# A mixture-of-experts layer whose work items shrink from 256 to 192 slots, with the hi and lo parts of the second block side by side in one stationary operand

## The diff under test

An item holds at most 192 slots: a first block of 128 rows, as before, and a second block of at most 64. In the second block the hi and the lo parts of the 64 rows stand side by side as one stationary operand of 128 columns, so that one product with `wh` and one with `wl` take the place of three. The lower 64 rows of the result then hold the hi rows and the upper 64 the lo rows: ScalarE copies the upper half out of PSUM (`fold`), and VectorE adds it to the lower half ahead of `clip` and in `out_dn`. The order of ScalarE's and VectorE's work in an item is also written anew as a loop over `s`; in it VectorE's `rest(i + 1, 1)` and ScalarE's `head(i + 1, 1)` stand ahead of `glu(i, nb, 3)` and `sigmoid(i, nb, 3)`. Gathers and transposes of the second block shrink to 64 rows, and the stores of an item are three. An expert with 193 to 256 tokens, one item before, needs two. The splits of `x` go by three parts instead of four. Left out below are counters of semaphores and the set-up.

```diff
-SLOTS = 2 * P
+SLOTS = P + P // 2
...
-        UNITS, KH = 12, KT // 2
+        UNITS, KH, HB = 12, KT // 2, SLOTS - P
...
-            xh = sbe("xh", [P, KT, SLOTS], f32r)
-            xl = sbe("xl", [P, KT, SLOTS], f32r)
-            ah = sbe("ah", [P, KT, SLOTS], f32r)
-            al = sbe("al", [P, KT, SLOTS], f32r)
+            xt = (sbe("xt0", [P, KT, 2, P], f32r), sbe("xt1", [P, KT, 2, HB], f32r))
+            at = (sbe("at0", [P, KT, 2, P], f32r), sbe("at1", [P, KT, 2, HB], f32r))
...
-            yb = sbe("yb", [P, 2, 512])
-            pick_q = sbe("pick_q", [P, 6, P], f32r)
+            low = sbe("low", [HB, 512])
+            yb = sbe("yb", [P, 2, 2, 512])
+            pick_q = sbe("pick_q", [P, 6, SLOTS], f32r)
...
+                if x < 2:
+                    return xt[0][:, 4 * x:4 * x + 4, :, :], PS[:, 6 + x, :].rearrange("p (k n) -> p k n", k=4)
+                return xt[1][:, :, :, :], PS[:, 6, :].rearrange("p (k n) -> p k n", k=KT)
...
+                cols = slice(0, 2 * P) if b == 0 else slice(2 * P, 2 * SLOTS)
+                return at[b][:, 2 * s:2 * s + 2, :, :], PS[:, 4 + s % 2, cols].rearrange("p (k n) -> p k n", k=2)
...
-                                for m, (x_, w_) in enumerate(((0, 0), (0, 1), (1, 0))):
-                                    ins = pe.matmul(PS[:, to + b, :], left[x_][:, k, b * P:(b + 1) * P],
-                                                    (wh, wl)[w_][:, u % NSPL, n, :],
-                                                    start=(k == 0 and m == 0), stop=False)
+                                if b == 0:
+                                    for x_, w_ in ((0, 0), (0, 1), (1, 0)):
+                                        ins = pe.matmul(PS[:, to, :], left[0][:, k, x_, :], (wh, wl)[w_][:, u % NSPL, n, :],
+                                                        start=(k == 0 and x_ == w_), stop=False)
+                                else:
+                                    for w_ in range(2):
+                                        ins = pe.matmul(PS[:, to + 1, :], left[1][:, k, :, :].rearrange("p m n -> p (m n)"), (wh, wl)[w_][:, u % NSPL, n, :],
+                                                        start=(k == 0 and w_ == 0), stop=False)
                             if kh == 1:
-                                ins = pe.matmul(PS[:, to + b, :], pick_q[:, q, :], bias[:, u // 8, :], start=False, stop=True)
+                                ins = pe.matmul(PS[:, to + b, :], pick_q[:, q, HB * b:HB * b + P], bias[:, u // 8, :],
+                                                start=False, stop=True)
...
+                    def cross(x):
+                        rows = slice(0, (P, P, HB)[x])
+                        for n in range((4, 4, KT)[x]):
+                            k = 4 * (x % 2) + n
+                            ins = pe.transpose(xparts(x)[1][:, n, :], xg[rows, x // 2, k * P:(k + 1) * P], ident[rows, rows])
...
-                        for b in range(nb):
+                        for b, rows in ((0, slice(0, P)), (1, slice(0, HB)))[:nb]:
                             for n in range(2):
-                                ins = pe.transpose(PS[:, 4 + s % 2, (2 * b + n) * P:(2 * b + n + 1) * P],
-                                                   av[:, b, n * P:(n + 1) * P], ident[:, :])
+                                ins = pe.transpose(aparts(s, b)[1][:, n, :],
+                                                   av[rows, b, n * P:(n + 1) * P], ident[rows, rows])
...
+                        for b in range(nb):
+                            to, bank_ = aparts(s, b)
+                            ins = act.activation(to[:, :, 0, :], bank_, ACT.Copy)
+                        ins.then_inc(e_ah, 1)
...
+                        if u in (1, 11):
+                            act.wait_ge(e_dn, 2 * i + (2 if u == 1 else 3))
+                        if nb == 2:
+                            act.wait_ge(e_used, used(i, u))
+                            act.activation(low[:, :], PS[P - HB:P, to + 1, :], ACT.Copy).then_inc(e_fo, 1)
+                        else:
+                            act.sem_inc(e_fo, 1)
...
-                            head(i, 6)
-                            head(i, 7)
-                            sigmoid(i, nb, 0)
-                            head(i, 8)
-                            a_head(i, nb, 0)
-                            head(i, 9)
-                            sigmoid(i, nb, 1)
-                            head(i, 10)
-                            a_head(i, nb, 1)
-                            head(i, 11)
-                            sigmoid(i, nb, 2)
-                            head(i + 1, 0)
-                            a_head(i, nb, 2)
-                            sigmoid(i, nb, 3)
-                            head(i + 1, 1)
+                            for s in range(4):
+                                head(i + (6 + 2 * s) // UNITS, (6 + 2 * s) % UNITS)
+                                if s >= 1:
+                                    a_head(i, nb, s - 1)
+                                fold(i, nb, 2 * s + 1, bank(nb, s))
+                                head(i + (7 + 2 * s) // UNITS, (7 + 2 * s) % UNITS)
+                                sigmoid(i, nb, s)
                             x_head(i + 1, 0)
                             x_head(i + 1, 1)
                             head(i + 1, 2)
                             a_head(i, nb, 3)
                             x_head(i + 1, 2)
-                            x_head(i + 1, 3)
                             head(i + 1, 3)
+                            fold(i, nb, 10, 0)
                             head(i + 1, 4)
+                            fold(i, nb, 11, 2)
                             head(i + 1, 5)
                         by_blocks(act, i, body)
...
+                        to, bank_ = xparts(x)
+                        dve.wait_ge(e_xh, 3 * i + x + 1)
+                        dve.tensor_tensor(to[:, :, 1, :], bank_, to[:, :, 0, :].bitcast(f32), ALU.subtract).then_inc(e_xl, 1)
...
+                        for b in range(nb):
+                            to, bank_ = aparts(s, b)
+                            ins = dve.tensor_tensor(to[:, :, 1, :], bank_, to[:, :, 0, :].bitcast(f32), ALU.subtract)
+                        ins.then_inc(e_al, 1)
...
                     def clip(i, nb, s):
-                        dve.wait_ge(e_used, used(i, 2 * s + 1))
+                        if nb == 2:
+                            both = PS[0:HB, bank(nb, s) + 1, :]
+                            dve.wait_ge(e_fo, 6 * i + s + 1)
+                            dve.tensor_tensor(both, both, low[:, :], ALU.add).then_inc(e_ad, 1)
+                            dve.wait_ge(e_ad, 4 * i + s + 1)
+                        else:
+                            dve.wait_ge(e_used, used(i, 2 * s + 1))
+                            dve.sem_inc(e_ad, 1)
                         dve.tensor_scalar(cl[:, 0:nb, :], halves(nb, s)[1], 8.0, -6.0, ALU.min, ALU.max).then_inc(e_cl, 1)
...
-                        if nb == 2 or d == 0:
-                            dve.wait_ge(e_yd, 32 * i + 16 * d + 16)
-                        dst = yb[:, :, :] if nb == 2 else yb[:, d:d + 1, :]
-                        dve.tensor_copy(dst, PS[:, 2 * d:2 * d + nb, :]).then_inc(e_dn, 1)
+                        if d == 0:
+                            dve.wait_ge(e_yd, 48 * i + 16)
+                        if nb == 2:
+                            dve.tensor_copy(yb[:, d, 0, :], PS[:, 2 * d, :])
+                            dve.wait_ge(e_fo, 6 * i + 5 + d)
+                            dve.tensor_tensor(yb[0:HB, d, 1, :], PS[0:HB, 2 * d + 1, :], low[:, :], ALU.add).then_inc(e_dn, 1)
+                        else:
+                            dve.tensor_copy(yb[:, d, 0, :], PS[:, 2 * d, :]).then_inc(e_dn, 1)
...
-                            rest(i, 6)
-                            clip(i, nb, 0)
-                            rest(i, 7)
-                            glu(i, nb, 0)
-                            rest(i, 8)
-                            clip(i, nb, 1)
-                            a_rest(i, nb, 0)
-                            rest(i, 9)
-                            glu(i, nb, 1)
-                            rest(i, 10)
-                            clip(i, nb, 2)
-                            a_rest(i, nb, 1)
-                            rest(i, 11)
-                            glu(i, nb, 2)
-                            rest(i + 1, 0)
-                            clip(i, nb, 3)
-                            a_rest(i, nb, 2)
-                            glu(i, nb, 3)
-                            rest(i + 1, 1)
+                            for s in range(4):
+                                rest(i + (6 + 2 * s) // UNITS, (6 + 2 * s) % UNITS)
+                                clip(i, nb, s)
+                                if s >= 1:
+                                    a_rest(i, nb, s - 1)
```

(131 more changed lines are left out.)

## The program it belongs to

```python
def _moe(xn, router_w, router_b, w_up, b_up, w_down, b_down):
    ...
    top_v, top_i = lax.top_k(logits, TOP_K)          # 4 of 32
    gate = jax.nn.softmax(top_v, axis=-1).astype(xt.dtype)
    ...
    def block(args):
        toks, gts, e = args
        h = xt[toks] @ w_up[e] + b_up[e]             # 1024 -> 2048
        glu = jnp.minimum(h[:, ::2], SWIGLU_LIMIT)
        lin = jnp.clip(h[:, 1::2], -SWIGLU_LIMIT, SWIGLU_LIMIT)
        act = glu * jax.nn.sigmoid(SWIGLU_ALPHA * glu) * (lin + 1.0)
        y = act @ w_down[e] + b_down[e]              # 1024 -> 1024
        return y * gts[:, None]
    ...
```

## Baseline

| | before |
|---|---|
| time, median of 3 runs | 3205.16 us (3204.22 to 3208.07) |
| time of the profiled execution | 3204.12 us |
| its span | 3202.6 us |
| PE busy | 2819.6 us, 88% |
| VectorE busy | 1947.1 us, 61% |
| ScalarE busy | 1389.7 us, 43% |
| mean granted TensorE clock | 0.937 |
| moved by DMA | 539.49 MB |

### One profiled run, no edit

The page is one execution under the profiler, slowest core; times in us unless marked ns, Lnnn a source line. Parts: engine busy times, 40 slices in busy tenths (PEclk is TensorE's granted clock), DMA queues, the critical chain, the costliest instruction groups (busy, mean ns, idle before and its releaser), DMA issues. The chain is left out here.

```text
span 3202.6 us, 41172 instructions
## 1 busy us (share of the span) xinstructions
PE 2819.6 (88%) x14432; PEld 2334.6 (73%) x14433; DVE 1947.1 (61%) x2477; ACT 1389.7 (43%) x1563; POOL 428.4 (13%) x373
## 2 busy tenths in 40 slices
PE   6998775888888694899999999999999999999980
PEld 5887553777877573777888887888887788888870
DVE  4210583566555443688576668768758976556557
ACT  3211574332222211576455547646547764444431
POOL 2000002333222013011010001101001110000003
PEclk8999896999999686899999999999999999999995
DMA  3111000000000333699576759858759985555637
GB/s 90 53 46 36 18 14 20 1 1 1 1 1 1 140 94 113 203 340 323 197 279 227 255 192 352 316 197 289 270 189 348 365 316 197 197 197 197 214 132 316
DMA packets 278035, 539.49 MB, mean 168 GB/s; under 512 B 19329, under 2 KB 50306, under 8 KB 277826
## 3 DMA queue, kind: packets, MB, share of 16 engines
q1 hardware_dynamic: 254402, 461.25, 41.5%
q0 software_dynamic: 23552, 77.14, 6.3%
HBM read 497.03 MB, written 41.31 MB: 168 GB/s over the span
## 5 line engine op out<-in xcount | busy, mean ns | idle before, releaser
L1692 DVE TENSOR_TENSOR wl<-raw,wh 128x2048 fp32r<-128x2048 f32 x390 | 892.3, 2289 | 247.8 <-ACT wh L1635 244.0
L1635 ACT ACTIVATE wh<-raw 128x2048 fp32r<-128x2048 f32 x390 | 747.2, 1917 | 405.5 <-PE PS L1579 247.4
L1575 PE MATMUL PS<-wh,xh 128*128 128x512 f32 x1568 | 620.8, 396 | 11.1 <-DVE wl L1692 5.0
L1575 PE MATMUL PS<-wh,xl 128*128 128x512 f32 x1568 | 613.1, 391 | 0.0
L1575 PE MATMUL PS<-wl,xh 128*128 128x512 f32 x1568 | 612.7, 391 | 0.0
L1575 PEld LDWEIGHTS PS<-wh,xh 128*128 128x128 f32 x1568 | 295.7, 189 | 76.6 <-DVE yb L1726 8.2
L1575 PEld LDWEIGHTS PS<-wh,xl 128*128 128x128 f32 x1568 | 295.3, 188 | 62.5
L1575 PEld LDWEIGHTS PS<-wl,xh 128*128 128x128 f32 x1568 | 295.9, 189 | 59.2
L1575 PE MATMUL PS<-wh,ah 128*128 128x512 f32 x784 | 314.9, 402 | 9.2 <-DVE al L1704 9.2
L1575 PE MATMUL PS<-wh,al 128*128 128x512 f32 x784 | 306.7, 391 | 0.0
L1575 PE MATMUL PS<-wl,ah 128*128 128x512 f32 x784 | 305.9, 390 | 0.0
(11 more groups left out here) (348 smaller groups left out, 4137.4 us busy)
## 6 DMA issues: line engine op xcount, KB each, us to landing
raw<-in_exp_w_up_dram SPq DMA_DIRECT2D x262, 1024.0 KB, 5.3
raw<-in_exp_w_down_dram SPq DMA_DIRECT2D x128, 1024.0 KB, 5.0
ys_d<-yb POOLq DMA_DIRECT2D x34, 512.0 KB, 3.5
win<-in_w_in_dram SPq DMA_DIRECT2D x26, 512.0 KB, 3.7
ys_d<-yb POOLq DMA_DIRECT2D x30, 256.0 KB, 5.1
xo<-in_x_dram SPq DMA_DIRECT2D x8, 512.0 KB, 4.7
h_d<-xo SPq DMA_DIRECT2D x8, 512.0 KB, 3.5
xn_d<-xn SPq DMA_DIRECT2D x8, 512.0 KB, 3.9
```

Of the source, the lines that this page charges most:

```text
L1575: ins = pe.matmul(PS[:, to + b, :], left[x_][:, k, b * P:(b + 1) * P], (wh, wl)[w_][:, u % NSPL, n, :], start=(k == 0 and m == 0), stop=False)
L1635: act.activation(wh[:, u % NSPL, :, :], raw[:, u % NRAW, :, :], ACT.Copy).then_inc(e_hi, 1)
L1692: dve.tensor_tensor(wl[:, u % NSPL, :, :], raw[:, u % NRAW, :, :], wh[:, u % NSPL, :, :].bitcast(f32), ALU.subtract).then_inc(e_lo, 1)
```

## Measured

Change in run time: -4.9%.

The changed kernel takes 3047.02 us (median of 4 runs, 3045.9 to 3050.46) against 3206.61 us before in the same comparison: a ratio of 0.9505, 95% interval 0.9488 to 0.9521, or 159.6 us less. The prediction on record was 3045 us with a range of 3010 to 3100.

What follows compares the result with a forecast made beforehand. PE was taken to bound two-block items and DMA one-block items. Terms of -185, -14, -10 and +43 us summed to -166, giving 3039 us, shaded to 3045 us for experts over 192 tokens; range 3010 to 3100.

Steps and rivals of the forecast that it cites:

- the 48 products: Second block of each two-block item: 48 products fewer at 0.226 us each, 10.9 us an item, 17 times, 185 us gained.
- What bounds a two-block item: Expert stage: PE bounds two-block items, busy for 71.96 of 72.5 us at the full granted clock, with DMA at 0.59.
- The number of items: Expert stage: no expert over 192 tokens taken as likeliest; each such expert costs a further one-block item, 38.6 us.
- The wait ahead of unit 9: Two-block items: chain to the last glu some 8 us against about 6 of PE; with `a_rest` wait, 2.5 us an item, 43 us.
- The shorter transposes: Second block of two-block items: 64-row transposes save perhaps 0.8 us an item, 14 us in all.
- One-block items bound by the bytes: One-block items: DMA bounds them at 367 GB/s; gathering 0.26 MB less of 14.2 MB saves 0.7 us each, 10 us.
- experts with over 192 tokens: Expert stage: one or two quite possible, time shaded to 3045 us; five or more add 193 us, about 3232 us.

## Looking back

### Why the prediction was right, and which of its steps were not

The main cause of the measured 159.6 us is the 48 products of 128 x 128 by 128 x 512 that TensorE (PE) no longer runs in each of the 17 two-block items, the experts with more than 128 tokens. In the changed kernel with a third product put back for every slice of the second block (the one with `wh` issued twice, so that the results of these blocks are wrong), and nothing else altered, the time was 3215.6 us, 1.0031 times that of the kernel before: the whole gain was gone. The products stand 0.227 us apart, so they are worth 10.9 us an item, 185 us in all; 25 us of that, net, came back as other things: dearer transposes and new waits in two-block items and a later end of the stage, against 1.1 us saved in each one-block item.

- **What bounds a two-block item: right.** PE was busy for 71.96 of 72.5 us before, so products taken away shorten the item one for one. It went to 63.7 us; the prediction's terms come to 63.3 us. The granted clock was 1.00 in both.
- **The number of items: right, and the page could not show it.** The prediction took it as likeliest that no expert has over 192 tokens. The profile after has 32 items, 17 of them of two blocks, and 390 weight splits, all as before. Had five experts passed 192, the gain would have been gone, at an estimated 5 x 37.5 = 188 us.
- **The wait ahead of unit 9: right in kind, too large.** Unit 9, the second weight unit of the down projection, needs the result of the last glu. The prediction priced the chain to it, of transposes, ScalarE's copy of the upper half (`fold`), a 1.9 us copy (`head`) and a 2.3 us split (`rest`) of the next item's weights and two glu steps, at 8 us against 6 us of PE's work, and counted 2.5 us an item for this wait and the one behind it. In the trace the chain takes 7.35 us from the start of the transposes to the end of the glu. Unit 9 starts 1.4 us later than before the change, counted from the transposes ahead of it, and 1.15 us of that are PE's wait. The wait ahead of unit 10 grew from 0.54 to 0.80 us, but only because the transposes ahead of it ended sooner: from the fourth set of activation transposes to unit 10 it is 1.94 us, and was 2.02 us. The expensive link is the reordered `head` and `rest`, not the fold: with sigmoid and glu put ahead of them the wait at unit 9 was gone, with fold and addition still there, and the item took 62.3 us.
- **The shorter transposes: wrong in sign.** The prediction gave them 0.8 us an item as a gain. Four activation transposes took 0.57 us with two of them at 64 x 64, and 0.35 us when all were 128 x 128. Three of an item's four sets make 0.7 us lost; behind the fourth unit 10 waits for VectorE, and no time was lost up to there. The eight token transposes of the second block, which stand there too, did get shorter, 0.66 instead of 1.04 us, but that same wait took up what they saved. With full-size activation transposes in the changed kernel the time was 3039.4 us, 7.6 us less than 3047.0. The trace shows a gap of 0.17 us in the weight loads where the 64-row ones follow the 128-row ones. The Trainium skill, page "TensorEngine Tiling (Array Packing)", section Key Properties, states that changing the tiling mode drains TensorE. If 64-row transposes among 128-row ones are such a change, the gap in the trace agrees in direction; no run here separates such a drain from other costs of a 64-row load.
- **One-block items bound by the bytes: wrong.** The prediction read the DMA share of 1.01 as the bound and gave 0.7 us an item to smaller gathers. With the full gathers put back in the changed kernel a one-block item still took 37.5 us, at 378 GB/s, and the kernel 3048.8 us. PE bounds these items too: it was busy for 37.68 of 38.60 us before, and for 37.21 of 37.50 us after. Of the measured 1.1 us an item 0.8 us came from the new order: with the old order in the last group a one-block item took 38.3 us, and PE waited 0.9 us for VectorE's split of the tokens, as it did before the change. What gave the other 0.3 us was not tried alone.

For a two-block item the measured terms are -10.9 for the products, +0.7 for three sets of activation transposes, +1.4 for the later start of unit 9 and -0.1 from the fourth set to unit 10: -8.9, against -8.8 measured. The predicted terms were -10.9, -0.8 and +2.5: -9.2.

The close total, 3045 us against 3047.02 us, is in part luck. The predicted terms sum to 3039 us, and 6 us were added for experts with over 192 tokens, of which there are none. Within the sum, the transposes were 25 us off (14 us predicted as a gain, 11 us measured as a loss) and the waits 21 us off (43 against 22 us), and these two go opposite ways. One-block items gained about 16 us instead of 10, for another reason than the one given, and the 6.8 us that follow were not in the sum.

One thing stays open. Between the last store's issue and the first gather of the next stage GpSimd sat idle for 11.0 us after the change and 4.2 us before, and for 11.0 to 11.9 us in all four altered kernels. These 6.8 us are part of the 159.6 us as a loss. The bytes are not what it waits for: after the change the DMA engines moved the last store's bytes until about 2957.6 us and nothing more until the next stage issued its first transfer at 2965.8 us. Whether the time comes with the new form of the last stores or with the stage's end was not tried.

### What to carry to other kernels

Where TensorE is busy for all of an item, count the products by what stands in the stationary operand: two half-filled ones side by side cost one product, and the copy and addition that this calls for ran on engines that were idle and made TensorE wait at unit 9 only because other work stood in the same chain. Look then for the place where TensorE waits for a result that passes through the other engines, and see what stands in their queues ahead of it: here a split for later cost more than the fold did, and the same order helped the other kind of item, so the order belongs to each kind by itself. A DMA share near 1 isn't yet a bound: see whether any engine waits for a transfer.

### What the runs showed of the hardware

- A transpose of 64 x 64 beside ones of 128 x 128 was dearer than another of full size: 0.57 us for a set of four against 0.35 to 0.36 us. Eight of 64 x 64 in a row were cheaper than eight of full size: 0.66 us against 1.04 us.
- In one-block items the DMA engines moved 378 GB/s with their share at 1.02 to 1.03, and the item was no longer than at 370 GB/s: at that share, 8 GB/s more were still to be had.
- At a granted clock of 1.00 (2.4 GHz) a 128 x 128 by 128 x 512 product in fp32r went through every 0.227 us with a new weight load of 0.188 us for each, so the loads were hidden behind the products. The Trainium skill, page "TensorE: Matmul & The Clock Gate", section Back-to-back issue gap, gives N / 2.4 + 2.5 ns, that is about 216 ns for 512 columns, and 131 ns for a sustained stream of such products with their weight loads. The trace is near the first and far from the second.
